# Inverting unit-triangular 128x128 matrices: the 32x32 diagonal blocks by substitution on VectorE, the rest by doubling on TensorE

### What is the reference?

```python
incl = idx[:, None] >= idx[None, :]
strict = idx[:, None] > idx[None, :]
diff = gam[..., :, None] - gam[..., None, :]
dec = jnp.where(incl, jnp.exp(jnp.where(incl, diff, 0.0)), 0.0)
kb = kc * bc[..., None]
a_mat = jnp.where(strict, jnp.einsum('nbhik,nbhjk->nbhij', kb, kc) * dec, 0.0)
t_mat = lax.linalg.triangular_solve(eye + a_mat, jnp.broadcast_to(eye, a_mat.shape),
                                    left_side=True, lower=True)
u = t_mat @ (vc * bc[..., None])
w = t_mat @ (kb * eg)
```

### What was edited?

Only two doublings are left, from blocks of 32 to 64 and from 64 to 128. The inverse of the 32x32 diagonal blocks is worked out on VectorE for all seven jobs at once: 7 jobs times 4 heads are 28 matrices, each with 4 diagonal blocks in the four quarters of the partitions. ACT copies the blocks of `At` out into a 128 x (32x32) tile, in which the matrix number is the last index; a 32x32 transpose then puts the matrix number and the quarter on the partitions, with the block's 32x32 elements along the free dimension. There 31 steps of substitution follow, each with two multiplications and two subtractions, one pair for the lower and one for the upper triangle. One transpose brings the result back as `Q`; for its transpose `P`, DVE first copies it with the two indices exchanged, and then transposes that copy. ACT places the blocks of `Q`, DVE those of `P`, in tiles that POOL has cleared. All seven jobs are prepared in one sequence ahead of this, with PSUM banks and exponent buffers in rotation. The copies on ACT that spread the row values are gone (TensorE transposes a broadcast column instead), and so are the two passes that formed the start of each inverse, with the TensorE transpose and the ACT copy of it. The two jobs whose inverses were put out during the second group's preparation (`LATE`) are now put out between the two groups. The core's own rows of x go to another buffer and are loaded after the tenth step of the scans (before: right after the first part of `w_out`).

```diff
-LEVELS = [1 << i for i in range(7)]
+BLK = 32
+LEVELS = [32, 64]
...
-        EARLY = [0, 1, 2]
+        EARLY = [0, 1]
+        N_LEV = len(LEVELS)
...
-        x_buf = view(131, D)
+        x_buf = view(83, D)
...
-            sp.dma_start(x_buf, xv[OWN]).then_inc(sm["x2_in"], 16)
...
             load_wo(sp, 2)
+            sp.wait_ge(sm["ds_mm"], N_CTX + 6)
+            sp.dma_start(x_buf, xv[OWN]).then_inc(sm["x2_in"], 16)
...
 # PE
-                        last = mm(ps[:, 2 * s + d, h * P:(h + 1) * P], iv[g][s]["gbc"][:, 4 * d + h, :], ident,
+                        last = tr(ps[:, 4 * (q % 2) + d, h * P:(h + 1) * P],
+                                  rowv[:, c, g0 + h:g0 + h + 1].broadcast_to([P, P]), ident)
...
+            for q in range(NJ):
+                if q not in EARLY:
+                    row_values(q)
+                key_products(q)
             for g, group in enumerate(INVERSES):
-                for s, q in enumerate(group):
-                    pe.wait_ge(sm["q_step"], 2 * (q + 1))
-                    for h in range(H):
-                        last = tr(ps[:, 2 * s, h * P:(h + 1) * P], q_of(q)[:, h * P:(h + 1) * P], ident)
-                    last.then_inc(sm["tr_mm"], 1)
-                for lev in range(6):
+                for lev in range(N_LEV):
...
 # ACT
+            def take_blocks(q):
+                act.wait_ge(sm["at_done"], total(n_at, q + 1))
+                if q == 0:
+                    act.wait_ge(sm["cleared"], 1)
+                for d in range(P // BLK):
+                    rows = slice(d * BLK, (d + 1) * BLK)
+                    op = A(blocks[rows, :, H * q:H * q + H].rearrange("p i h -> p h i"),
+                           At_of(q)[rows, :, d * BLK:(d + 1) * BLK], ACT.Copy)
+                op.then_inc(sm["blk_in"], 1)
...
+            for d in range(P // BLK):
+                rows = slice(d * BLK, (d + 1) * BLK)
+                A(Q_all[rows, :, d * BLK:(d + 1) * BLK],
+                  Q_blk[rows, :, 0:NJ * H].rearrange("p i m -> p m i"), ACT.Copy).then_inc(sm["q_placed"], 1)
...
 # DVE
-                    V.tensor_tensor(Qc, b["At"], heads(cst("sib1")), ALU.mult).then_inc(sm["q_step"], 1)
-                    dve.wait_ge(sm["q_step"], 2 * q + 1)
-                    V.tensor_tensor(Qc, heads(ident), Qc, ALU.subtract).then_inc(sm["q_step"], 1)
...
+            def invert_blocks():
+                dve.wait_ge(sm["blk_in"], NJ)
+                V.transpose(A_blk, blocks).then_inc(sm["blk_step"], 1)
+                dve.wait_ge(sm["cleared"], 3)
+                for j in range(BLK - 1):
+                    lo, up = slice(j + 1, BLK), slice(0, BLK - 1 - j)
+                    to_j, from_j = slice(0, j + 1), slice(BLK - 1 - j, BLK)
+                    n, w = BLK - 1 - j, j + 1
+                    f_lo = step_lo[:, 0:n * w].rearrange("p (a b) -> p a b", b=w)
+                    f_up = step_up[:, 0:n * w].rearrange("p (a b) -> p a b", b=w)
+                    done = 1 + 4 * j
+                    dve.wait_ge(sm["blk_step"], max(done - 1, 1))
+                    V.tensor_tensor(f_lo, A_blk[:, lo, j:j + 1].broadcast_to([P, n, w]),
+                                    T_blk[:, j:j + 1, to_j].broadcast_to([P, n, w]), ALU.mult
+                                    ).then_inc(sm["blk_step"], 1)
+                    dve.wait_ge(sm["blk_step"], done)
+                    V.tensor_tensor(f_up, A_blk[:, up, BLK - 1 - j:BLK - j].broadcast_to([P, n, w]),
+                                    T_blk[:, BLK - 1 - j:BLK - j, from_j].broadcast_to([P, n, w]), ALU.mult
+                                    ).then_inc(sm["blk_step"], 1)
+                    dve.wait_ge(sm["blk_step"], done + 1)
+                    V.tensor_tensor(T_blk[:, lo, to_j], T_blk[:, lo, to_j], f_lo, ALU.subtract
+                                    ).then_inc(sm["blk_step"], 1)
+                    dve.wait_ge(sm["blk_step"], done + 2)
+                    V.tensor_tensor(T_blk[:, up, from_j], T_blk[:, up, from_j], f_up, ALU.subtract
+                                    ).then_inc(sm["blk_step"], 1)
+                dve.wait_ge(sm["blk_step"], 1 + N_BLK)
+                V.transpose(Q_blk, T_blk).then_inc(sm["q_blk_done"], 1)
+                V.tensor_copy(A_blk, T_blk.rearrange("p i j -> p j i")).then_inc(sm["p_blk_done"], 1)
+                dve.wait_ge(sm["p_blk_done"], 1)
+                V.transpose(P_blk, A_blk).then_inc(sm["p_blk_done"], 1)
+                dve.wait_ge(sm["p_blk_done"], 2)
+                for d in range(P // BLK):
+                    rows = slice(d * BLK, (d + 1) * BLK)
+                    V.tensor_copy(P_all[rows, :, d * BLK:(d + 1) * BLK],
+                                  P_blk[rows, :, 0:NJ * H].rearrange("p j m -> p m j")).then_inc(sm["p_placed"], 1)
+
+            for q in range(1, NJ):
+                exponents(q)
+                matrix(q - 1)
+            matrix(NJ - 1)
+            invert_blocks()
             for g, group in enumerate(INVERSES):
                 if g == 1:
-                    inverses_out(LATE[0])
...
+                    for q in LATE:
+                        inverses_out(q)
...
-                for lev in range(6):
+                for lev in range(N_LEV):
```

More of the change, by code:

```diff
@@ L77 @@
 CONSTS = ["ident", "triu", "tril", "ones", "swap"]
-MASKS = ["neg_f", "neg_b"] + [f"sib{b}" for b in LEVELS] + [f"alt{b}" for b in LEVELS[1:]]
+MASKS = ["neg_f", "neg_b"] + [f"{kind}{b}" for kind in ("sib", "alt") for b in LEVELS]
 def segments(n):
@@ L221, in hybrid_block, with U_of @@
         QKo = view(135, 2, H * P)
+        U_PLACE = [job[-1] for job in JOBS] + [job[1] for job in JOBS if len(job) == 3]
+        def U_of(c):
+            return U_all[:, U_PLACE.index(c), :]
         def lanes_of(q):
@@ L229, in q_of @@
         def q_of(q):
[L230 removed]
+            return U_all[:, q, :]
         def total(f, q):
@@ L241, in weighed_by_act @@
         def weighed_by_act(q):
-            return any(q in group[1::2] for group in INVERSES)
+            return q % 2 == 1
         def n_w(q):
@@ L264, in n_ua, with At_of, P_of, E_of @@
             return n_um(q) // 2
[L266 to L270, removed]
-        EARLY = [0, 1, 2]
+        At_all = view(0, NJ * H, P)
+        P_all = view(14, NJ * H, P)
+        Q_all = view(115, NJ * H, P)
+        E_ring = [view(28, 2 * H, P), view(32, 2 * H, P)]
+        tmp_ring = [view(36, H, P), view(38, H, P)]
+        def At_of(q):
+            return At_all[:, H * q:H * q + H, :]
+        def P_of(q):
+            return P_all[:, H * q:H * q + H, :]
+        def E_of(q):
+            return E_ring[q % 2]
+        def tmp_of(q):
+            return tmp_ring[q % 2]
+        SQ = BLK * BLK
+        blocks = view(40, BLK, BLK)
+        A_blk = view(44, BLK, BLK)
+        T_blk = view(48, BLK, BLK)
+        step_lo, step_up = view(52, 256), view(139, 256)
+        Q_blk = view(40, BLK, BLK)
+        P_blk = view(28, BLK, BLK)
+        N_BLK = 2 * 2 * (BLK - 1)
+        def slot_buf(m, n, x):
+            return {"M": view(m, H, P), "N": view(n, H, P), "X": view(x, H, P)}
+        slot = [slot_buf(b, b + 2, b + 4) for b in (28, 34, 40, 46)]
+        iv = [slot, [slot[0], slot[1], slot_buf(177, 179, 141)]]
+        EARLY = [0, 1]
+        N_LEV = len(LEVELS)
         def inv_index(g, lev, s):
-            return 6 * sum(len(q) for q in INVERSES[:g]) + lev * len(INVERSES[g]) + s
-        LAST_UPD = 2 * 6 * len(JOBS)
+            return N_LEV * sum(len(q) for q in INVERSES[:g]) + lev * len(INVERSES[g]) + s
+        LAST_UPD = 2 * N_LEV * NJ
         def n_mask(g, lev, s):
             by_dve = s % 2 == 1
-            count = sum(1 for gg, group in enumerate(INVERSES) for ll in range(6) for ss in range(len(group))
+            count = sum(1 for gg, group in enumerate(INVERSES) for ll in range(N_LEV) for ss in range(len(group))
                         if (gg, ll, ss) <= (g, lev, s) and (ss % 2 == 1) == by_dve)
@@ L752, in _, with row_values, key_products @@
             pe.wait_ge(sm["GP_done"], 1)
[L754 to L758, removed]
+            def row_values(q):
+                pe.wait_ge(sm["gt_d"], GT_ALL)
+                if q < 2:
                     pe.wait_ge(sm["evac_done"], NG - 1)
                     pe.wait_ge(sm["halo_done"], NG - 1)
[L762 to L765, removed]
+                else:
+                    pe.wait_ge(sm["ex_done"], total(n_ex, q - 1))
+                for d, (c, g0) in enumerate(lanes_of(q)):
                     for h in range(H):
-                        last = mm(ps[:, 2 * s + d, h * P:(h + 1) * P], iv[g][s]["gbc"][:, 4 * d + h, :], ident,
+                        last = tr(ps[:, 4 * (q % 2) + d, h * P:(h + 1) * P],
+                                  rowv[:, c, g0 + h:g0 + h + 1].broadcast_to([P, P]), ident)
+                last.then_inc(sm["gb_mm"], 1)
+            def key_products(q):
+                if q < 2:
+                    pe.wait_ge(sm["aux_read"], len(AUX))
```

(112 more changed lines are left out.)

122 lines of the change are left out of this document (28 added, 94 removed).

### What does the profiler show before the change?

The page is one execution under the profiler, slowest core; times in us unless marked ns, Lnnn a source line. Parts: engine busy times, 40 slices in busy tenths (PEclk is TensorE's granted clock), DMA queues, the critical chain, the costliest instruction groups (busy, mean ns, idle before and its releaser), DMA issues. The chain is left out here.

```text
span 725.7 us, 7998 instructions; the slowest of 8 cores (721.3 to 725.7 us)
## 1 busy us (share of the span) xinstructions
PE 622.3 (86%) x3240; PEld 434.2 (60%) x3240; DVE 378.3 (52%) x602; ACT 184.6 (25%) x325; POOL 191.9 (26%) x156
## 2 busy tenths in 40 slices
PE   0698999999999996979995849999299989988886
PEld 0523655555565544535553839999199956856772
DVE  0812001311121557257555688989968865567761
ACT  3623104000120244533324720003000023413420
POOL 0000010230000013033300356672678583212200
PEclk9998999999999999899998869999679999999999
DMA  8999310011272111100000000000000002253000
GB/s 254 343 330 305 97 59 29 29 59 58 88 211 90 47 30 58 41 18 29 2 0 0 16 1 1 1 1 1 1 1 1 1 0 89 73 160 88 1 1 29
DMA packets 9732, 47.88 MB, mean 66 GB/s; under 512 B 1088, under 2 KB 1472, under 8 KB 8288
## 3 DMA queue, kind: packets, MB, share of 16 engines
q1 hardware_dynamic: 9696, 47.37, 20.8%
HBM read 44.22 MB, written 3.15 MB: 65 GB/s over the span
## 5 line engine op out<-in xcount | busy, mean ns | idle before, releaser
L646 PE MATMUL ps<-arena 128*128 128x512 f32 (+4 forms) x928 | 285.1, 465 | 4.1 <-DVE arena L1391 2.1
L646 PEld LDWEIGHTS ps<-arena 128*128 128x128 f32 x928 | 158.4, 193 | 122.4 <-issue 109.6
L1980 POOL TENSOR_TENSOR arena<-arena 128x512 f32<-128x512 f32 x42 | 57.0, 1370 | 35.2 <-DVE arena L1733 28.9
L1609 DVE SCALAR_TENSOR_TENSOR arena<-arena,cols 128x1312 f32<-128x1312 f32 (+1 forms) x48 | 61.9, 1290 | 1.7
L844 PE MATMUL ps<-arena 128*128 128x128 f32 x336 | 45.0, 294 | 1.8 <-POOL arena L1980 1.8
L844 PEld LDWEIGHTS ps<-arena 128*128 128x128 f32 x336 | 42.9, 208 | 3.3 <-POOL arena L1980 3.3
L861 PE MATMUL ps<-arena 128*128 128x128 f32 x336 | 44.2, 276 | 0.0
L854 PE MATMUL ps<-arena 128*128 128x128 f32 x312 | 42.9, 281 | 0.0
L861 PEld LDWEIGHTS ps<-arena 128*128 128x128 f32 x336 | 40.9, 193 | 0.2 <-DVE arena L1726 0.2
L1459 DVE TENSOR_TENSOR arena<-ps,arena 128x512 f32<-128x512 f32 (+1 forms) x6 | 3.3, 557 | 70.1 <-PE ps L722 70.0
L854 PEld LDWEIGHTS ps<-arena 128*128 128x128 f32 x312 | 38.8, 195 | 0.8 <-DVE arena L1726 0.7
(11 more groups left out here) (257 smaller groups left out, 883.0 us busy)
## 6 DMA issues: line engine op xcount, KB each, us to landing
arena<-in_w_in SPq DMA_DIRECT2D x30, 512.0 KB, 4.1
arena<-in_ada_w SPq DMA_DIRECT2D x6, 2048.0 KB, 23.8
arena<-in_x SPq DMA_DIRECT2D x9, 512.0 KB, 10.0
arena<-in_w_out SPq DMA_DIRECT2D x8, 512.0 KB, 6.9
dk_spill<-arena SPq DMA_DIRECT2D x1, 1280.0 KB, 10.2
dv_spill<-arena SPq DMA_DIRECT2D x1, 1280.0 KB, 12.8
arena<-dk_spill SPq DMA_DIRECT2D x1, 1280.0 KB, 6.8
arena<-dv_spill SPq DMA_DIRECT2D x1, 1280.0 KB, 7.2
```

Source lines behind the costliest of these rows:

```text
L646: last = nc.tensor.matmul(ps[:, 3 * parity + bank, at:at + w], w_ring[:, i % W_RING, k * P:(k + 1) * P], hT[:, k, s:s + w], start=(k == 0) ...
L1609: op = V.scalar_tensor_tensor(out=dst[:, 0:n], in0=src[:, j:j + n], scalar=wj, in1=dst[:, 0:n], op0=ALU.mult, op1=ALU.add)
L1980: G.tensor_tensor(b["M"], b["P"], mask, ALU.mult).then_inc(sm["m_done"], 1)
```

### How fast was the old version?

| | before |
|---|---|
| median of 3 runs | 744.95 us |
| lowest and highest run | 744.2 and 797.69 us |
| span of the profiled execution (slowest core) | 725.7 us |
| spans of the eight cores | 721.3 to 725.7 us |
| granted clock, mean of a core | 0.950 to 0.960 |
| PE busy | 622.3 us (86%) |
| DVE busy | 378.3 us (52%) |
| ACT busy | 184.6 us (25%) |
| POOL busy | 191.9 us (26%) |

### Faster or slower?

Run time went down by 6.0%.

| | before | after |
|---|---|---|
| median | 744.58 us | 699.66 us |
| range | 744.16 to 797.69 us | 697.87 to 700.83 us |
| span of the profiled execution | 725.7 us | 698.1 us |
| ratio of times | | 0.940, 95% interval 0.938 to 0.942 |

The account below looks back on a forecast made before the run. The prediction took PE's doublings to bound preparing and inverting the matrices, with the scans waiting for the last inverse. Removing 95 us and adding 56 gave 745 - 39 = 706 us, range 693 to 720.

Parts of the forecast that it names:

- What ended the stage: From 399 to 581 us: PE-bound doublings set the length; removing four of six per group saves 46 + 33 = 79 us.
- The base of the sum: Whole kernel: the net gain of 39 us was subtracted from 745 us, giving 706 us.
- The price of the substitution: 124 serial DVE operations in 31 steps: 32 us if neighbours overlap, 46 if whole latency shows; 36 taken.
- The transposes, the reordering copy and the placing: Around the substitution on DVE: some 9,000 elements with the last job's gathering, about 10 us added.
- The way to a slower kernel: Substitution steps: short strided broadcast rows at 3.2 ns per element cost 69 us, not 23; about 752 us; slower by over 2%: 0.03.
- The preparation: Before the doublings: two DVE passes per inverse gone, one pipeline instead of two fills; shrinks by about 16 us.
- The starts of the two groups: PE idle some 45 us, restarting at the lower clock, with the longer way through mask copies: 2 us allowed.
- VectorE's share of it: Between the groups: putting out the two early jobs delays the second group by about 8 us.
- The load of x: Late load before the final addition: still has tens of us to spare and costs nothing.
- The sum: Whole stage: 95 us removed, 56 us added, net gain 39 us.

### Why was the prediction right?

**What ended the stage.** The prediction said that TensorE's doublings of the inverses bound the stretch from 399 to 581 us, so that leaving out four of six in each group would shorten the whole kernel. That was right and is the main cause of the measured gain: the kernel went from 744.6 to 699.7 us, and the stretch from the last gate value to the last update of an inverse from 179.5 to 138.7. With the substitution undone (seven doublings from the identity, the new preparation kept) that stretch took 192.9 us, 54 more than after; the one execution of that kernel whose clock had fallen to a like degree took 759.8 us, 60 more. A doubling took 11.5 us in the group of four jobs and 8.1 in the group of three, where the forecast had 11.5 and 8.3 and 79 us for all eight.

**The base of the sum.** The forecast subtracted from a median of 745 us what it had read in a trace with a span of 725.7. The two are different kinds of execution: in the trace TensorE's clock had not fallen ahead of the stage. The forecast did not know that, and it did no harm, as the stage has the same length on cores with the fall (179.8 us) and without it (179.4 to 179.7 in the same execution).

**The price of the substitution.** The forecast took 36 us for 124 short VectorE operations, between 32 if neighbours overlap and 46 if they don't. The 46 counts some elements twice: by the rows it used, an operation of 512 elements at 0.69 us and one of 28 at 0.18, the fixed part is 0.15 us and the sum without overlap 42. They took 31.4, at the lower bound: an operation of 256 elements lasts 0.42 us and the next starts after 0.335. Each depends only on the one before its neighbour; 128x512 passes that read the result of their neighbour start 0.73 us after it, and one that doesn't 0.61. With the 31 steps left out the phase between preparation and doublings took 9.65 us against 41.2, so all of their time is serial, and the kernel took 669.8 and 672.7 us against 699.7. The transposes, the reordering copy and the placing were put at 10 us and measured 9.7 to 9.8. The way to a slower kernel, short strided rows with broadcast inputs at 3.2 ns per element, did not come about; they ran at about 1.05.

**The preparation.** Its gain was put at 16 us, for two VectorE passes per job left out and one pipeline instead of two. It measured 17.5 (56.7 to 39.2 us). The forecast did not split it. With the two passes put back the preparation grew by 8.6 us and the kernel from 700.1 to 710.6, so they are about half of it; how the rest divides between the single pipeline and the copies and transposes left out stays open.

**The starts of the two groups: the step that was mis-sized.** The forecast allowed 2 us for the lower clock after TensorE's pause and for the mask copies. The starts cost 6.7 us more than before. The first group took 27.5 us for two doublings of 11.5, 4.5 above, where the six of before took 69.3, 0.4 above six of them (11.48 each). The second took 23.5 for two of 8.13, 7.2 above, where the 53.5 of before was 4.7 above. PE and POOL in the kernel after show how (start, us, line; idle before and its releaser in brackets):

```profile
495.80 1.70 POOL L2079 TENSOR_TENSOR arena<-arena 128x512 f32<-128x512 f32 x1 [43.77 <-ACT arena L1291]
...
497.56 2.08 PE L887 MATMUL ps<-arena 128*128 128x128 f32 x8 [49.66 <-POOL arena L2079]
...
506.84 1.06 PE L901 MATMUL ps<-arena 128*128 128x128 f32 x8
...
530.66 2.86 POOL L2025 TENSOR_TENSOR arena<-arena 128x512 f32<-128x512 f32 x2 [1.29 <-DVE arena L1714]
533.48 1.26 POOL L2079 TENSOR_TENSOR arena<-arena 128x512 f32<-128x512 f32 x1
...
534.79 2.08 PE L887 MATMUL ps<-arena 128*128 128x128 f32 x8 [12.25 <-POOL arena L2079]
```

Eight matmuls of one job take 2.08 us after the pause and 1.06 later. With TensorE kept busy through the pause by idle products, the first group's doublings took 20.8 us from the first matmul, against 25.6. Between the groups PE is idle for 12.25 us, since GpSimd must first add up the early jobs' inverses (until 533.5 us) before it makes the masks of the second group; in the kernel before that lay in the preparation. VectorE's share of it, 7.3 us for writing those inverses, had been put at 8.

**The load of x.** It was said to cost nothing. It is issued at 651.9 us and takes 3.3 us to land; VectorE asks for it at 693.3.

**The sum.** Removed 78.5 + 17.5 = 96.0 us, against 95 in the forecast; added 31.4 + 9.8 + 7.3 + 6.7 = 55.2, against 56. The net of the stage is 40.8 us, where 39 was forecast. That the sum came so near is in part luck: the price of the steps was 4.6 us too high and hid that of the starts, 4.7 too low. The times differ by 44.9. The other 4 us lie outside the stage: on the slowest cores of two profiled executions with the fall, the stage begins at 419.5 us before and at 415.4 after, and what follows it is as long (144.1 us). Over the fallen cores it begins at 417.0 to 419.5 before and at 412.0 to 415.4 after. No run isolates why.

### What carries over to other kernels?

When a serial chain on one engine is replaced by one on another, price the replacement by the start-to-start distance of its operations, not by their durations, and arrange them so that each depends on the one before its neighbour (a version with each depending on its neighbour was not run). Batch small problems across partitions until an operation does some hundred elements: here 28 matrices with four blocks each shared 124 operations of 31.4 us in all, and with their transposes and copies 41.2 us stand in place of 78.5. Count what the first round after the new phase needs (masks, clock, work that used to hide in a stage that is now gone) as a term of its own; here it was 6.7 us where 2 had been allowed.

### What did the runs show of the hardware?

- A copy of 32 partitions by 896 elements takes 1.73 us on ScalarE and 0.92 on VectorE, and a 32-partition copy of 128 elements 0.42 on ScalarE:

```profile
L1291 ACT ACTIVATE arena<-arena 32x896 f32<-32x896 f32 x4 | 6.9, 1734 | 34.2 <-DVE arena L1765 34.2
...
L1772 DVE COPY arena<-arena 32x896 f32<-32x896 f32 x4 | 3.7, 917 | 0.1
```

- TensorE's clock can fall between 200 and 400 us on a busy engine, on some cores and not on others of the same execution, in the same program. On one core of the kernel before the engine was busy for 49 of 50 us ahead of it, at 1.00, and the clock then was 0.88, 0.79 and 0.77 in the next three stretches (columns: start:end, length, busy us of PE, PEld, DVE, ACT and POOL, clock, DMA share, GB/s):

```profile
150.00:200.00 50.00, 49.16 (x208) 27.94 (x206) 3.98 (x9) 4.61 (x9) 2.93 (x6) 1.00 0.19 53
200.00:250.00 50.00, 48.89 (x173) 27.56 (x173) 15.80 (x30) 5.89 (x12) 0.76 (x2) 0.88 0.38 116
250.00:300.00 50.00, 46.64 (x152) 27.28 (x151) 25.70 (x41) 21.20 (x33) 9.10 (x9) 0.79 0.14 42
300.00:350.00 50.00, 46.17 (x127) 25.20 (x126) 21.37 (x48) 19.41 (x32) 7.53 (x7) 0.77 0.11 32
```

It costs 15 to 22 us of span, a third to a half of what this change brings; what sets it off was not found.

- The part behind the last inverse takes 144.1 us or 146.9 on cores that run the same program, in the kernel before and after alike. The stretch from 60 to 90 us behind the last update has a granted clock of 1.00 in the one (core 0 of after) and of 0.94 in the other (core 1 of the same execution).
